# A hybrid decoder layer on eight cores: the channel mixer with all of up ahead of all of down, residual and activations through DRAM

### What does this kernel compute?

```python
def rmsnorm(x, g):
    xf = x.astype(jnp.float32)
    y = xf * lax.rsqrt(jnp.mean(xf * xf, axis=-1, keepdims=True) + EPS)
    return (y * g.astype(jnp.float32)).astype(x.dtype)

def causal_dwconv(x, prev, w):
    L = x.shape[1]
    xp = jnp.concatenate([prev.astype(x.dtype), x], axis=1)
    y = w[0] * xp[:, 0:L] + w[1] * xp[:, 1:L + 1] + w[2] * xp[:, 2:L + 2]
    return y, xp[:, -(CONV_W - 1):]

# in layer(...), after both mixers
    h = x + merged @ w_o
    n2 = rmsnorm(h, norm_ffn_g)
    a, gt = jnp.split(n2 @ w_ffn_up, 2, axis=-1)
    gc, ffn_new = causal_dwconv(gt, ffn_prev, ffn_conv_w)
    ff = (jax.nn.silu(gc + ffn_conv_b) * a) @ w_ffn_down
    return h + ff, conv_new, S, ffn_new

# in reference(...)
    y_prompt = rmsnorm(hp[:, N_META:], final_norm_g)
    y_sample = rmsnorm(hs, final_norm_g)
```

### What was edited?

The whole up projection (44 chunks) now runs ahead of the down projection. For a pair of chunks the gate half comes first, then the value half; the convolution's first tap is on ACT, the other two on DVE, in pieces of other widths, and the product comes under the next pair. The chunks 16 to 29 (the part `KEPT`) stay in SBUF; the other 30 are stored to DRAM and read back into the room that the normalised input and the up buffers leave. The residual is stored to DRAM as it is made, and read back in pieces of 128 x 512. Down runs column group by column group, each with three parts of 16, 14 and 14 chunks; the sum of squares of a group is taken as it is completed, the final norm's weight is multiplied on then for groups 0 to 2, and group 0 goes to DRAM and back. The last step scales each tile by its row factor (ACT: groups 0 and 1, DVE: 2 and 3) and stores four pieces per tile.

```diff
-FPARTS = [8, 10, 10, 8, 8]
-NAS = 12
+DPARTS = [(0, 16), (16, 14), (30, 14)]
+KEPT = 1
...
+def down_order():
+    return [(g, p) for g in range(4) for p in ((0, 1, 2) if g == 3 else (1, 0, 2))]
...
+    for c2 in range(FC // 2):
+        pl.append(("w_ffn_up", 0, 16, DFF + 256 * c2, 256))
+        pl.append(("w_ffn_up", 0, 16, 256 * c2, 256))
+    for g, p in down_order():
+        c0, n = DPARTS[p]
+        pl.append(("w_ffn_down", c0, n, 512 * g, 512))
...
+        for c2 in range(FC // 2):
+            c = 2 * c2
+            under = {0: [("gs0", 0), ("gs0", 1)]} if c2 == 0 else {0: [("prod", c - 2)], 1: [("prod", c - 1), ("gcol", c - 2),
+                     ("gcol", c - 1)], 2: [("gs0", c), ("gs0", c + 1)]}
+            under[5] = [("tap", c), ("tap", c + 1), ("conv1", c)]
             b = self.next_blk()
+            for j in range(2):
+                for i in range(3):
+                    x = (divmod(3 * j + i, 2)[1], divmod(3 * j + i, 2)[0]) if c2 == 0 else (j, i)
+                    self.add("FS", "g", c + x[0], x[1], banks=(self.nbank(6 if c2 == 0 and x[1] < 2 else 8),), blk=b)
+                    if c2 == 0 and x[0] == 1 and x[1] < 2:
+                        self.add("n6b", self.n6 - 2 + x[1], banks=(self.bank(6), self.bank(7)))
+                    for it in under.get(3 * j + i, ()):
+                        self.add(*it)
+            under = {0: [("conv2", c)], 1: [("silu", c), ("conv1", c + 1)], 2: [("conv2", c + 1)], 4: [("silu", c + 1)]}
+            b = self.next_blk()
+            for j in range(2):
+                for i in range(3):
+                    self.add("FS", "a", c + j, i, banks=(self.nbank(8),), blk=b)
+                    for it in under.get(3 * j + i, ()):
+                        self.add(*it)
+        self.add("up_end")
+        for it in [("prod", FC - 2), ("prod", FC - 1), ("gcol", FC - 2), ("gcol", FC - 1), ("late",)]:
+            self.add(*it)
+        self.last = list(range(R.NO - 2)) + [R.NO - 1, R.NO - 2]
+        order = down_order()
+        for x, (g, p) in enumerate(order):
+            b = self.next_blk()
+            first, final = x % 3 == 0, x % 3 == 2
+            if x == 3:
+                self.add("z_in", 2)
+            if x == 4:
+                self.add("z_in", 3)
+            if x == 10:
+                self.add("z_back")
+            before = None
+            for ti in self.last:
+                self.add("D", g, p, ti, banks=(self.nbank(8),), blk=b)
+                if final and before is not None:
+                    self.after_sum(g, before)
+                before = ti
+            if final:
+                self.after_sum(g, before)
+
+    def after_sum(self, g, ti):
+        if g < 3:
+            self.add("zg", g, ti)
+        else:
             self.add("fin_a", ti)
+            self.add("fin_b", ti)
...
# PE
         elif kind == "D":
+            g, p, ti = a
+            c0, n = DPARTS[p]
             blk = block(st.blk)
             m = R.OUT[ti][1]
+            if p == KEPT:
+                q.wait_ge(S.actb, 3 * (c0 + n))
             else:
+                q.wait_ge(S.act_in[p], 16 * n)
+            group(bk[0], m, 512, lambda kc: L.act[c0 + kc][:, ti * 128:ti * 128 + m], lambda kc: blk[:, kc, :], n, col_split(m))
...
# ACT
+        elif kind == "fin_b":
+            ti, = a
+            m = R.OUT[ti][1]
+            q.wait_ge(S.rstd8, P.last.index(ti) + 1)
+            q.wait_ge(S.z[ti], 64)
+            go(L.zback[ti][0:m, :], L.zback[ti][0:m, :], AF.Copy, scale=C.st8[0:m, ti, 6:7])
+            q.wait_ge(S.zg, R.NO + P.last.index(ti) + 1)
+            go(L.zg[1][ti][0:m, :], L.zg[1][ti][0:m, :], AF.Copy, scale=C.st8[0:m, ti, 6:7]).then_inc(S.zfa, 1)
...
# DVE
+        elif kind == "gs0":
+            c, = a
+            g, p = L.gte[c % 2], c // 4
+            gs = g[:, R.LG + 2:R.LG + 162].rearrange("p (s t) -> p s t", s=16)
+            q.wait_ge(S.h_out[0], 64)
+            q.wait_ge(S.xn6, 5)
+            q.wait_ge(S.spg[p % 2], 16 * (p // 2 + 1))
...
+        elif kind == "fin_b":
+            ti, = a
             m = R.OUT[ti][1]
+            q.wait_ge(S.gf[3], 16)
             q.wait_ge(S.rstd8, P.last.index(ti) + 1)
+            q.wait_ge(S.zg, 2 * R.NO + P.last.index(ti) + 1)
+            x, y = L.zg[3][ti][0:m, :], L.zg[2][ti][0:m, :]
+            stt(x, x, C.st8[0:m, ti, 6:7], L.gfin[1][0:m, :], ALU.mult, ALU.mult)
+            ts(y, y, C.st8[0:m, ti, 6:7], ALU.mult).then_inc(S.zfd, 1)
...
# SyncE (the DMA queue)
+        elif kind == "n6a":
+            k, = a
+            if k:
+                t0, m = R.OUT[k - 1]
+                q.wait_ge(*drained("W", 3, k))
+                sp.dma_start(out=C.h_d[t0 - LEAD:t0 - LEAD + m, :], in_=L.z[k - 1][0:m, :]).then_inc(S.h_out[k > 4], 16)
         elif kind == "spg":
+            q.wait_ge(S.h_out[0], 64)
+            q.wait_ge(S.xn6, 5)
             load_spg(a[0])
+        elif kind == "prod":
+            c, = a
+            if part_of(c) != KEPT:
+                q.wait_ge(S.actb, 3 * c + 3)
+                sp.dma_start(out=C.act_ds[R.name][c], in_=L.act_to[c][:, :]).then_inc(S.spill[c % 2], 16)
...
+        elif kind == "up_end":
+            q.wait_ge(S.h_out[0], 64)
+            q.wait_ge(S.h_out[1], 16 * (R.NO - 4))
+            q.wait_ge(*K.filled("FS", "a", FC - 1, 2))
+            for ti in P.last[:4]:
+                load_piece(0, ti, L.zg[0][ti], C.h_d, S.z[ti])
+            for x in range(2):
+                n = sum(1 for e in range(x, DPARTS[KEPT][0], 2))
+                q.wait_ge(S.spill[x], 16 * n)
+            for c in range(*DPARTS[0]):
+                sp.dma_start(out=L.act[c][:, :], in_=C.act_ds[R.name][c]).then_inc(S.act_in[0], 16)
+            for ti in P.last[4:]:
+                load_piece(0, ti, L.zg[0][ti], C.h_d, S.z[ti])
+            load_gfin(0)
+            load_gfin(1)
+        elif kind == "late":
+            q.wait_ge(S.actb, 3 * FC)
+            q.wait_ge(S.gcol, FC)
+            for x in range(2):
+                q.wait_ge(S.spill[x], 16 * sum(1 for e in range(x, FC, 2) if part_of(e) != KEPT))
+            for c in range(DPARTS[2][0], FC):
+                sp.dma_start(out=L.act[c][:, :], in_=C.act_ds[R.name][c]).then_inc(S.act_in[2], 16)
+            for ti in P.last:
+                load_piece(1, ti, L.zg[1][ti], C.h_d, S.zb[ti])
...
+        elif kind == "z_back":
+            q.wait_ge(*K.filled("D", 3, 0, P.last[-1]))
+            for ti in P.last:
+                q.wait_ge(*drained("D", 2, 2, ti))
+            for ti in P.last:
+                load_piece(0, ti, L.zback[ti], C.z_d, S.z[ti])
         elif kind == "fin_b":
+            ti, = a
             t0, m = R.OUT[ti]
+            x = P.last.index(ti) + 1
+            q.wait_ge(S.zfa, x)
+            for g, v in ((0, L.zback), (1, L.zg[1])):
+                sp.dma_start(out=C.y[t0 - LEAD:t0 - LEAD + m, g * 512:(g + 1) * 512], in_=v[ti][0:m, :]).then_inc(S.y, 16)
+            q.wait_ge(S.zfd, x)
+            for g in (2, 3):
+                sp.dma_start(out=C.y[t0 - LEAD:t0 - LEAD + m, g * 512:(g + 1) * 512], in_=L.zg[g][ti][0:m, :]).then_inc(S.y, 16)
```

More of the change, by code:

```diff
@@ L89, in __init__, with part_of @@
         self.QUADS = [tuple(whole[:4]), tuple(whole[4:])] + [(t,) for t in range(1 + self.NFULL, self.NCH)] + [(0,)]
[L92 to L109, removed]
+def part_of(c):
+    return next(p for p, (c0, n) in enumerate(DPARTS) if c0 <= c < c0 + n)
+def down_order():
+    return [(g, p) for g in range(4) for p in ((0, 1, 2) if g == 3 else (1, 0, 2))]
 def weight_plan(prefix):
@@ L815, in __init__ @@
[L815 to L825, removed]
@@ L826, in __init__ @@
-        self.gcol = [first("gcol%d" % i, [128, NP, NCOL]) for i in range(2)]
-        self.gfin = ar.at("gfin", [128, D], F32, R0)
-        self.junk = ar.at("junk", [128, 512], BF16, R2 + NAS * TY * 2 + 64)
+        o_e = o5 + ZSZ + 1088
+        self.junk6 = ar.at("junk6", [128, 512], BF16, o5 + ZSZ)
+        t = Bump(ar, o_end, AR)
+        self.xn = [t("xn%d" % i, [128, D], BF16) for i in range(2)]
+        o_s = up64(R1 + KC * TH * 2)
+        t = Bump(ar, o_s, o5)
+        t = Bump(ar, R1, o_s)
@@ new lines, in __init__ @@
+        self.gte = [t("gte%d" % i, [128, LG + 2 + 160]) for i in range(2)]
+        self.asb = [t("asb%d" % i, [128, TH], BF16) for i in range(2)]
+        self.gcv = [t("gc%d" % i, [128, TY]) for i in range(2)]
+        t2 = t
+        t = Bump(ar, o_e, AR)
+        c0, n = DPARTS[KEPT]
+        kept = [t("act%d" % (c0 + i), [128, TY], BF16) for i in range(n)]
+        o_k = up64(t.off)
+        self.stage = [t("stage%d" % i, [128, TY], BF16) for i in range(2)]
+        self.gcol = [t("gcol%d" % i, [128, 4, NCOL]) for i in range(2)]
@@ new lines, in __init__ @@
+        t = t2 if up64(t2.off) + 1024 <= o_s else t
+        self.spg = [t("spg%d" % i, [128, 4, 32]) for i in range(2)]
+        t0, t1 = Bump(ar, R0, R1), Bump(ar, R1, o_s)
```

(115 more changed lines are left out.)

286 lines of the change are left out of this document (93 added, 193 removed).

### What does the profiler show before the change?

The page is one execution under the profiler, slowest core; times in us unless marked ns, Lnnn a source line. Parts: engine busy times, 40 slices in busy tenths (PEclk is TensorE's granted clock), DMA queues, the critical chain, the costliest instruction groups (busy, mean ns, idle before and its releaser), DMA issues.

```text
span 2524.6 us, 37840 instructions; the slowest of 8 cores (2497.3 to 2524.6 us)
## 1 busy us (share of the span) xinstructions
PE 2450.8 (97%) x14012; PEld 1284.1 (51%) x14012; DVE 1051.8 (42%) x2054; ACT 685.1 (27%) x1330; POOL 151.1 (6%) x285
## 2 busy tenths in 40 slices
PE   5999999999999999999999999999999999999997
PEld 3455454544555555555544555455545554554553
DVE  5425353535454232222233644534533453445357
ACT  5444444532212212000023522022202220220233
POOL 0000000000000000000000000000000000000000
PEclk9999999999999999999999999999999999999998
DMA  9414544445776565633253333332244224433334
GB/s 233 95 34 93 134 102 134 91 111 125 179 191 168 150 167 139 155 59 66 51 147 67 55 63 72 67 67 51 47 76 84 51 48 78 81 70 67 67 70 160
DMA packets 85461, 250.38 MB, mean 99 GB/s; under 512 B 8180, under 2 KB 10340, under 8 KB 82694
## 3 DMA queue, kind: packets, MB, share of 16 engines
q0 software_dynamic: 40464, 144.79, 32.5%
q1 hardware_dynamic: 44808, 103.08, 12.4%
HBM read 345.72 MB, written 46.52 MB: 155 GB/s over the span
## 4 chain that ended last, share of the span: by engine, by line
PE 93%; ACT 2%; DMA 2%; DVE 2%; issue 2%; SPq 0%; DVEq 0%; ACTq 0%
PE ps L915 87%; DMA a_S<-sgla 1%; PE ps L1102 1%; PE ps L1095 1%; DMA a_xb<-xo 1%; PE ps L1071 1%; PE ps L928 1%; PE ps L1082 1%; ACT L1224 1%; ACT a_Ao L1224 0%; PE ps L941 0%; PE ps L1079 0%; PE ps L1183 0%; DVE a_nT L1493 0%; DVE a_zx L1493 0%
## 5 line engine op out<-in xcount | busy, mean ns | idle before, releaser
L915 PE MATMUL ps<-a_nT,ring 128*128 128x406 bf16 (+3 forms) x4224 | 757.7, 337 | 1.9 <-ACT a_ogT L1224 1.4
L915 PE MATMUL ps<-a_n2T,ring 128*128 128x406 bf16 (+1 forms) x4224 | 727.6, 334 | 0.0
L915 PEld LDWEIGHTS ps<-a_nT,ring 128*128 128x128 bf16 x4224 | 407.0, 98 | 332.0 <-issue 25.2
L915 PEld LDWEIGHTS ps<-a_n2T,ring 128*128 128x128 bf16 x4224 | 408.5, 97 | 318.1 <-issue 1.6
L915 PE MATMUL ps<-ring,a_actb 128*128 128x512 bf16 (+1 forms) x1728 | 358.4, 380 | 0.0
L2107 POOL DMA_DIRECT2D ring<-wflat x280 | 150.2, 545 | 2287.8 <-PE ps L915 2236.7
L915 PEld LDWEIGHTS ps<-ring,a_actb 128*128 128x128 bf16 (+1 forms) x1728 | 159.2, 99 | 198.2 <-issue 13.4
L1493 DVE TENSOR_TENSOR a_z<-a_z,ps 128x512 f32<-128x512 f32 x216 | 147.4, 687 | 247.9 <-PE ps L915 246.2
L1496 DVE TENSOR_SCALAR a_gc<-a_gte,sb_cst 128x404 f32<-128x404 f32 (+3 forms) x176 | 66.8, 380 | 368.4 <-ACT a_gte L1224 368.2
L1224 ACT ACTIVATE a_asb<-ps 128x406 bf16<-128x406 f32 (+1 forms) x132 | 66.9, 507 | 516.8 <-PE ps L915 516.8
L1499 DVE SCALAR_TENSOR_TENSOR a_gc<-a_gte,sb_cst,a_gc 128x404 f32<-128x404 f32 (+3 forms) x352 | 188.5, 535 | 37.7 <-DVE a_gc L1496 0.9
(11 more groups left out here) (128 smaller groups left out, 1405.6 us busy)
## 6 DMA issues: line engine op xcount, KB each, us to landing
ring<-wflat POOLq DMA_DIRECT2D x272, 512.0 KB, 7.4
a_S<-sgla SPq DMA_DIRECT2D x64, 512.0 KB, 5.8
o_glas<-a_S SPq DMA_DIRECT2D x64, 512.0 KB, 3.6
a_xb<-xo SPq DMA_DIRECT2D x9, 1024.0 KB, 11.5
a_z<-xo SPq DMA_DIRECT2D x9, 1024.0 KB, 16.5
y<-a_z SPq DMA_DIRECT2D x18, 512.0 KB, 3.1
o_glap<-a_U SPq DMA_DIRECT2D x4, 512.0 KB, 2.8
ring<-wflat POOLq DMA_DIRECT2D x8, 256.0 KB, 8.7
```

What stands on the lines that cost most here:

```text
L915: ins = pe.matmul(ps[p0:p0 + M, b, 0:N], lhsT=lhs(kc), rhs=rhs(kc), start=kc < split, stop=kc >= kcn - split)
```

### What were the times without the change?

| | before |
|---|---|
| median of 3 runs | 2528.07 us (2519.61 to 2578.58) |
| span of the profiled execution, slowest core | 2524.6 us |
| spans of the 8 cores | 2497.3 to 2524.6 us |
| mean granted TensorE clock of the cores | 0.990 to 0.995 |
| PE busy | 2450.8 us (97%) |
| DVE busy | 1051.8 us (42%) |
| ACT busy | 685.1 us (27%) |
| DMA moved | 250.38 MB, mean 99 GB/s |
| share of PE in the chain that ended last | 93% |

### What happened to the run time?

Slower: a run takes 0.8% more time than it did.

| | before | after |
|---|---|---|
| median of 5 runs | 2528.07 us | 2544.88 us |
| profiled execution: time, span of its slowest core | 2528.07, 2524.6 us (core 4) | 2545.64, 2544.3 us (core 6) |
| ratio after to before, 95% interval | | 1.008 [1.0061, 1.0100] |
| even cores, mean: first matmul of up to last matmul | 1093.3 us | 1108.5 us |
| even cores, mean: last matmul to the end | 18.3 us | 22.5 us |

The change costs 0.8%.

A forecast was written before the change was run, and what follows sets the result against it. TensorE was taken to bound the kernel, busy for all 200.00 us in 1800:2000. The span of 2524.6 us plus 4 + 2 + 1 us, put on the median of 2528, was given as 2533 us, range 2518 to 2562.

The forecast's parts named there:

- three places: Where the prediction added time: a wait between up and down 4 us, the tail 2, the start of up 1.
- That reordering gives TensorE nothing: In the mixer: the matmuls are kept, TensorE has no idle time to win back but the tail; no gain.
- The hand-over from up to down: Between up and down, 16 chunks (5.0 MB) must land during the kept 14: wait 0 to 10 us, likeliest 4.
- the 10.5 us by which its transfers exceeded the work over them: Between up and down: 37.6 + 34 = 72 us of transfers for 61.5 us of work, if nothing overlaps.
- The start of up: Up may wait a few us for the gate state behind 10 MB of stores; counted as 1 us.
- The tail: Last pass: 3.0 us of matmuls per tile, 3.1 us of store issues; shorter chain and store backlog, net plus 2 us.
- the final chain gets shorter: In the tail: 512-column scaling on two engines shortens the final chain, minus 1 to 2 us.
- the backlog of stores: In the tail: output stores still outstanding cost 0 to 8 us.
- 4 + 2 + 1 us: The summed terms: wait between up and down 4 us, tail 2, start of up 1.
- The strong way to be slower: All eight cores get about 200 GB/s each; down parts and tail wait, 50 us or more, 2585 us; slower by over 2%: 0.08.

### Why was the prediction right, and which sizes were off?

The prediction was 2533 us, within 2518 to 2562 and within 2%; measured were 2544.88 us against 2528.07, ratio 1.008 [1.0061, 1.0100]. It had the change a little slower, from three places, and those three are where the time went. But its terms came to 7 us and the kernel lost 16.8: each was sized too low, and one was missing. In what follows the mixer is the time from the first matmul of the up projection to the last matmul, and the tail the time from there to the end.

The main cause is that TensorE, which on the even cores waited for no other engine and no DMA in the mixer before, now stands still for DMA in two places: where down takes over from up, 6.9 us in the mean of the four even cores, and at the start of up, 4.8 us (there through DVE, which waits for the gate state). With these waits taken away (gate state loaded early, half of the spilled chunks read back) the mixer of the even cores fell from 1108.5 us to 1092.8, and before the change it was 1093.3.

**That reordering gives TensorE nothing: right, but for some 2 us.** TensorE was already busy for 200.00 of 200 us in the mixer. The 1092.8 us without the waits for chunks still hold 1.4 us of waiting, so TensorE's own work is some 2 us shorter than in the 1093.3 us before. DVE's 150 us less of work bought no more than this.

**The hand-over from up to down, predicted as a wait of 0 to 10 us, likeliest 4: the largest term, and mis-sized.** The prediction took less than half of the 10.5 us by which its transfers exceeded the work over them, so it let the weights' and the chunks' queue overlap in part. They didn't: in 14 us at the start of the hand-over the weights' queue had 66.1% of the DMA engines' time and the queue of the chunks and the residual 34.4%, 1.27 MB; in the next 14 us, with the weights nearly through, the latter had 94.4% and 4.85 MB. The even cores waited 6.1 to 8.4 us, 6.9 in the mean, and the odd ones 8.8 to 16.7 us. (The full difference would have been too much for the even cores.) It is mainly the bytes: with 8 of the 16 chunks read in the first down part that comes from DRAM, all of this wait was gone on the even cores (the late stores behind these loads were then issued 9 us sooner, too). The Trainium skill, "DMA: Bandwidth & Descriptors", section "SWDGE vs HWDGE vs iDMA", says that both kinds of queue feed the same 16 engines, which go round-robin between them. The trace agrees that the engines are shared: the two queues' shares add up to 100.5% and 104.8%.

**The order of the issues, not in the prediction: a part of it.** The last two chunks were stored behind 28 loads and landed after 27.4 us, which held back the 14 loads of the last part. With these stores put first the second of an even core's two waits was gone, but the first grew: together 5.2 us and not 6.9, while the odd cores waited 22.8 to 24.5 us and the time was 2547.72 us.

**The start of up, predicted 1 us: 4.2 to 5.5 us.** The mechanism was named (the 64 KB gate state behind 10 MB of stores); the load took 12.44 us, and 1 us was too little. Loaded ahead of the last four stores, the wait was 1.4 us. The gain didn't add: the time fell by a few us only (2542.18 us), since the waits for chunks grew by 2.3 us in the mean.

**The clock, missing from the sum.** Behind most of the waits TensorE ran below full rate. On core 6 the mean granted clock was 0.50 in 1429:1433, the lower of the two levels (1.2 GHz against 2.4), and 0.66 in 2179:2184 and 0.57 in 2219:2224, means over both. The 4160 matmuls of up behind a wait of 5.4 us took 718.02 us, behind one of 1.4 us 715.16. On core 6 the mixer lost 19.5 us against the kernel with the waits removed (1112.25 against 1092.80): 12.4 us are waiting (13.8 less the 1.4 that stay), and 7.1 us are matmuls run slower. But on core 0 a wait of 3.99 us cost nothing beyond its length: the 160 matmuls behind it took 33.19 us, where behind a wait of 2.78 us on core 6 they took 34.88. What tells such waits apart, no run here shows. The Trainium skill, "TensorE: Matmul & The Clock Gate", section "What's actually happening", has the array's clock halved after idle time. The trace agrees where the granted clock was 0.50 behind the three waits at the start of up; behind the wait on core 0 it was 1.00.

**The tail, predicted plus 2 us: plus 4.2 us in the mean.** The step that failed is "the final chain gets shorter, minus 1 to 2 us". In the mean of the even cores the chain from the last matmul to the end of the last store's issue got 2.9 us longer, from 10.4 to 13.2 us, and the rest, from there to the end, 1.3 us longer (the backlog of stores, predicted 0 to 8). In the last pass a tile has 14 matmuls, 3.06 us, and the round trip of DVE and ACT (sum, square, reduction, root, two scalings, then the next sum) takes 3.17 us, so the additions can't make up what they lose. They lose 1.5 us at the first tile, where ACT loads a table for 1.28 us (4.60 us between two additions and not 3.06), and 0.11 us at each full tile behind it; more comes at the tile of 64 rows, whose matmuls are short. That the table load weighs more than the 0.11 us per tile is read from the rows; no run moved it. With the root of the tile before taken ahead of the last tile's square, the chain was 0.4 us shorter.

**The sum.** In the mean of the even cores the mixer lost 15.1 us: 11.7 us of waits and some 5.4 us of lower clock, less the 2 us of shorter work. With 4.2 us of tail that is 19.3 us. On core 6, the slowest, it was 13.8 us of waits and 7.1 us of lower clock, less 2, and 2.9 us of tail, 21.8 us. The median times differ by less, 16.8 us; they also hold the stretch ahead of up, which varies by some us from core to core (on the even cores up began at 1405.5 to 1413.0 us before and at 1405.9 to 1410.8 us after). The prediction had 4 + 1 for the mixer and 2 for the tail.

**Two slips in its working.** The residual out and back with the scaled group 0 is 24.9 MB and not about 20: with 18.7 MB of chunks that makes the 43.6 MB by which the bytes of SyncE's queue grew. And 4 + 2 + 1 us on the median of 2528 are 2535 us; 2532 us is what they make on the span of 2524.6. Neither decides anything.

**The strong way to be slower** (all cores held to some 200 GB/s each, 50 us and more) did not come: a core got 264 GB/s in 2147:2176. Whether the neighbours' reads make a core's wait was tested for the odd cores: with the even cores reading half, the odd ones still waited 18.4 to 19.5 us. For the even cores it stays open: with the odd cores reading half, the second wait was 1.7 us in the mean and not 5.5, in one execution each.

### What carries over to other kernels?

Where TensorE is busy all of the time, an order that spares DVE work has next to nothing to win (some 2 us of 1093 here): count what the transfers at the seam need against the work that covers them, and add up the shares of the queues of one core, as they have the same engines. A wait of a few us can cost a slower stretch behind it as well, here 0 to 2.9 us, so put a term for it into the sum. A time won ahead of a stretch in which DMA is full is partly waited for in it, so measure such fixes together and not one by one.

### What did the runs show of the hardware?

- A refill of the weight ring (2 MB in four issues from GpSimd) held the queue of the chunks and the residual to 1.27 MB in 14 us; nearly alone, that queue moved 4.85 MB in 14 us, 346 GB/s, on one core.
- A load of 64 KB, issued behind 9.96 MB of stores on the same queue, landed after 12.44 us; two stores of 304 KB behind 28 loads after 27.4 us, with the DMA engines full for most of that time.
- A wait of TensorE of 2.78 us was followed by a stretch at a mean granted clock of 0.66, one of 3.99 us on another core by a stretch at 1.00.
- A table load of ACT took 1.28 us; in a last pass in which DVE and ACT had no slack, the additions behind it stayed late to the end.
- With the gate state loaded early, the odd cores stood 17.0 to 20.1 us, and not 8.8 to 16.7, as they came to the hand-over 4 to 6 us sooner and their chunks landed no sooner. That a second weight refill falls on unfinished loads fits the rows, but wasn't tested alone.
